# Routing a mixture of experts from token rows: h turned between the W_out blocks, logits taken from h, contiguous gather operands, products and choices in PSUM

### Which function is being tuned?

```
gl  = gelu(y_s) @ w_ssm_glu                      # 1024 -> 4096
y_a = gl[..., :2048] * sigmoid(gl[..., 2048:])
y_b = silu(layernorm(y)) @ w_conv_out            # 1024 -> 2048
m   = sigmoid(g_a) * y_a + sigmoid(g_b) * y_b
h   = x + m @ w_out                              # 2048 -> 2048

xn  = rmsnorm(h, norm_ffn_g)
lg  = xn @ w_router_group  + b_router_group      # 4 groups, the best one
le  = xn @ w_router_expert + b_router_expert     # 8 experts in it, the best two
gates = softmax over the two, times the group's softmax
h   = h + sum over the two experts of  gate * ((silu(xn @ gate_e) * (xn @ up_e)) @ down_e)
y   = rmsnorm(h, norm_final_g)
```

### What was edited?

1. `turn_tokens(g)` on PE stands between the W_out blocks: after the first block of turn i it turns the h of turn i-1 (12 transposes into banks 5 to 7) and adds that quarter to the router's logits, with tokens on the partitions and h as stationary operand (12 float32 matmuls of 36 columns into bank 4). The last of four stands behind the last block. The router's weights are multiplied by the norm's gain beforehand (a new 8 KB load on SP's queue and `wr_ready`).
2. DVE copies the turned rows (`token_rows`), ACT squares them with an accumulated sum (`token_squares`). The norm's factor is a column per token: root on ACT, with its table loaded ahead, and eight column operations. The logits are scaled by it. Column sums, xn channel-major, the logits' turning and the transposes of xn are gone.
3. ACT makes the gather's two sources straight from the rows of h: it reads them with 16 elements between neighbours, scales them and writes them with the channels in gather order; the gather's stationary operand is `k * P:(k + 1) * P`, contiguous. PE waits for the sources four k at a time. The gain is applied as xg is copied out.
4. In the choice of group and experts one operand of the large operations lies in PSUM (lg, lm, eq, o2, the slots' copy, iot).
5. The second expert's slots are 4, 5, 3 in place of 3, 4, 5; its gate and up loads are issued after `tok_t` and `logit_mm`, its down load after the gather. The h_keep transfers move from ACT's queue to SP's.
6. GLU: both products are made in PSUM, and the bank is given free after the second. `glu_products(2)` stands ahead of y. The eight scale operations of the layer norm go to ACT, as eight sigmoids and eight identities with scale and bias.
7. W_conv_out: all four operations of a half work on PSUM, and the bank is free after the last. Before W_out PE no longer waits for the last of them but before the data it needs.
8. Last stage: gain and scale are one DVE operation; POOL's multiplication and ACT's scaling are gone.
9. The loops of W_out on PE and ACT, and those of the GLU, W_conv_out and W_out on DVE, are written out.

```diff
-        V_PLAN, G_PLAN, GLU_PLAN, CO_PLAN, WO_PLAN, EXP_SLOTS = [2, 0], [1, 2, 0], [2, 0], [1, 2], [0, 1], ([2, 0, 1], [3, 4, 5])
+        V_PLAN, G_PLAN, GLU_PLAN, CO_PLAN, WO_PLAN, EXP_SLOTS = [2, 0], [1, 2, 0], [2, 0], [1, 2], [0, 1], ([2, 0, 1], [4, 5, 3])
...
+            sp.dma_start(at(GP, KD), i_["norm_ffn_g"][0].rearrange("(p k) -> p k", k=KD)).then_inc(sem("wr_in"), 16)
...
-            sp.wait_ge(sem("co_out1"), 1 + 2)
+            sp.wait_ge(sem("yb_done"), 1)
...
             expert_load(0, 0)
+            for j in range(NT):
+                sp.wait_ge(sem("hr_out"), 3 * NT + j + 1)
+                sp.dma_start(h_dram[j * TOK:(j + 1) * TOK, :], at(HROWS, NT, D, rows=TOK)[:, j, :]).then_inc(sem("h_out"), 16)
+            sp.wait_ge(sem("tok_t"), NT * 4)
+            sp.wait_ge(sem("logit_mm"), 1)
+            gate_up_load(1, 0)
             sp.wait_ge(sem("xg_act"), KD)
             sp.wait_ge(sem("xg_dve"), KD)
-            sp.wait_ge(sem("h_out"), 48)
-            expert_load(1, 0)
+            down_load(1, 0)
...
-            po.wait_ge(sem("back_in"), 32)
-            for j in range(NT):
-                po.wait_ge(sem("sum_done"), j + 1)
-                po.tensor_tensor(yg[:, j, 1, :], yg[:, j, 0, :], at(GF, D, rows=TOK), ALU.mult).then_inc(sem("gained"), 1)
...
+            wr = at(WR, KD, EG + EXPERTS)
+            def turn_tokens(g):
+                for j in range(NT):
+                    if g > 0:
+                        pe.wait_ge(sem("hr_out"), NT * (g - 1) + j + 1)
+                    for c in range(4):
+                        last = pe.transpose(pb[0:TOK, 5 + j, c * P:(c + 1) * P], ht[:, 4 * g + c, j * TOK:(j + 1) * TOK], ident)
+                    last.then_inc(sem("tok_t"), 1)
+                for k in range(4 * g, 4 * g + 4):
+                    for j in range(NT):
+                        last = mm(pb[0:TOK, 4, j * 36:(j + 1) * 36], ht[:, k, j * TOK:(j + 1) * TOK], wr[:, k, :],
+                                  k == 0 and j == 0, k == KD - 1 and j == NT - 1)
+                if g == 3:
+                    last.then_inc(sem("logit_mm"), 1)
+            for i in range(4):
                 for t in range(2):
                     pe.wait_ge(sem(f"wo_out{t}"), 1 + i)
+                    if i > 0 and t == 1:
+                        if i == 1:
+                            pe.wait_ge(sem("co_out1"), 1 + 2)
+                            pe.wait_ge(sem("wr_ready"), 1)
+                        turn_tokens(i - 1)
                     split_products(w_high, t, i * 2 + (WO_AT + t), KD, 256, m_high, m_low, [pb[:, 2 * t + c, 0:N] for c in range(2)],
-                                   *(m_ready if t == 0 else ()))
...
+                                   *(m_ready if t == 0 and i == 0 else ()))
+            for t in range(2):
+                pe.wait_ge(sem(f"wo_out{t}"), 1 + 4)
+            turn_tokens(3)
...
-            pe.wait_ge(sem("xnt_act"), 2 * NT * 4)
-            pe.wait_ge(sem("xnt_low"), NT * 4)
...
+                if k % 4 == 0:
+                    pe.wait_ge(sem("xnt_act"), 2 * NT * (k // 4 + 1))
+                    pe.wait_ge(sem("xnt_low"), NT * (k // 4 + 1))
...
-                        last = mm(pb[:, b, 0:N], parts[part][:, j, k::KD], oh[:, j, h * N:(h + 1) * N],
+                        last = mm(pb[:, b, 0:N], parts[part][:, j, k * P:(k + 1) * P], oh[:, j, h * N:(h + 1) * N],
...
-            act.activation(at(SQ, KC, CW), vp[:, :, 0:CW], ACT.Sigmoid).then_inc(sem("ln_act"), 1)
+            for func, out in ((ACT.Sigmoid, at(SQ, KC, CW)), (ACT.Identity, vp[:, :, 0:CW])):
+                if func == ACT.Identity:
+                    act.wait_ge(sem("ln_act"), 1 + KC)
+                for c in range(KC):
+                    act.activation(out[:, c, :], vp[:, c, 0:CW], func, scale=cv[:, c_lg + c:c_lg + c + 1],
+                                   bias=cv[:, c_lb + c:c_lb + c + 1]).then_inc(sem("ln_act"), 1)
...
+            def token_squares(g):
+                for j in range(NT):
+                    act.wait_ge(sem("hr_out"), NT * g + j + 1)
+                    if g > 0:
+                        act.wait_ge(sem("sq2"), NT * (g - 1) + j + 1)
+                    act.activation(at(XNT + 512 * j, 512, rows=TOK), hrows[:, j, g * 512:(g + 1) * 512], ACT.Square,
+                                   accum_out=at(SSQ, NT, 4, rows=TOK)[:, j, g:g + 1]).then_inc(sem("sq2"), 1)
+            for i in range(4):
                 for t in range(2):
...
+                    high(w_high, WO_PLAN[t], i + wo_fill[t], i * 2 + (WO_AT + t))
+                if i > 0:
+                    token_squares(i - 1)
+            act.activation(at(TMP, 1), ones[:, 0:1], ACT.Sqrt).then_inc(sem("root"), 1)
+            token_squares(3)
+            act.wait_ge(sem("var"), 2)
+            act.activation(at(RCOL + 2 * NT, NT, rows=TOK), at(RCOL + NT, NT, rows=TOK), ACT.Sqrt).then_inc(sem("root"), 1)
+            act.wait_ge(sem("r_col"), 1)
+            act.wait_ge(sem("sq2"), NT * 4)
+            for n in range(4 * NT):
+                g, j = divmod(n, NT)
+                turned = hrows[:, j, :].rearrange("q (p k) -> q k p", k=KD)[:, 4 * g:4 * g + 4, :]
+                scale = at(RCOL + 2 * NT + j, 1, rows=TOK)
+                part = slice(j * D + g * 512, j * D + (g + 1) * 512)
+                act.activation(at(XNT, NT * D, rows=TOK)[:, part].rearrange("q (k p) -> q k p", p=P), turned, ACT.Copy, scale=scale)\
...
             def glu_products(q):
                 dve.wait_ge(sem("block_done0"), glu_fill[1] + q + 1)
                 dve.wait_ge(sem("glub_out"), 1 + q + 1)
-                v.tensor_tensor(sb, pb[:, 0:4, 0:N], sb, ALU.mult).then_inc(sem("glua_out"), 1)
-                dve.wait_ge(sem("glua_out"), 1 + q + 1)
-                quad = bass.ds(q * 4, 4)
-                v.tensor_tensor(m_all[:, quad, :], sb, sg[:, quad, :], ALU.mult).then_inc(sem("glu_m"), 1)
+                quad = slice(4 * q, 4 * q + 4)
+                chain(v.tensor_tensor(pb[:, 0:4, 0:N], pb[:, 0:4, 0:N], sb, ALU.mult))
+                v.tensor_tensor(m_all[:, quad, :], pb[:, 0:4, 0:N], sg[:, quad, :], ALU.mult).then_inc(sem("glua_out"), 1)
...
-            for c in range(KC):
-                chain(v.tensor_scalar(vp[:, c, 0:CW], vp[:, c, 0:CW], cv[:, c_lg + c:c_lg + c + 1],
-                                      cv[:, c_lb + c:c_lb + c + 1], ALU.mult, ALU.add))
...
+            glu_products(2)
...
+                    total = pb[:, 4 * t:4 * t + 4, 0:N]
+                    dve.wait_ge(sem(f"block_done{CO_PLAN[t]}"), co_fill[t] + i + 1)
+                    chain(v.tensor_tensor(total, total, sg[:, KD + i * 8 + 4 * t:KD + i * 8 + 4 * t + 4, :], ALU.mult))
+                    chain(v.tensor_tensor(total, total, mf, ALU.add))
+                    ins = v.tensor_scalar(mh, total, 1.0, None, ALU.mult)
                     if t == 0:
                         chain(ins)
-                        chain(v.tensor_tensor(ml, mf, mh, ALU.subtract))
                     else:
                         ins.then_inc(sem("m_high"), 1)
                         dve.wait_ge(sem("m_high"), i + 1)
-                        v.tensor_tensor(ml, mf, mh, ALU.subtract).then_inc(sem("m_low"), 1)
-            chain.leave(2)
-            sums = at(SUMS, 2, N)
-            chain(v.memset(sums, 0.0))
+                    v.tensor_tensor(ml, total, mh, ALU.subtract).then_inc(sem(f"co_out{t}"), 1)
...
+            def token_rows(g):
+                for j in range(NT):
+                    dve.wait_ge(sem("tok_t"), NT * g + j + 1)
+                    v.tensor_copy(at(HROWS, NT, D, rows=TOK)[:, j, g * 512:(g + 1) * 512], pb[0:TOK, 5 + j, :]).then_inc(sem("hr_out"), 1)
+            for i in range(4):
+                residual(i, 0)
+                if i > 0:
+                    token_rows(i - 1)
+                residual(i, 1)
+            token_rows(3)
...
+            rev, iot = at(REV, EXPERTS, rows=TOK), pb[0:TOK, 2:4, 0:N]
+            chain(v.tensor_copy(rev, rev.bitcast(I32)))
+            dve.wait_ge(sem("iota_done"), 1)
+            dve.wait_ge(sem("wo_out1"), 1 + 4)
+            chain(v.tensor_copy(iot, at(IOT, SLOTS, rows=TOK).bitcast(I32).rearrange("p (h n) -> p h n", n=N)))
+            dve.wait_ge(sem("sq2"), NT * 4)
+            ss, vv, r, t_ = (at(RCOL + NT * n, NT, rows=TOK) for n in range(4))
+            chain(v.tensor_reduce(ss, at(SSQ, NT, 4, rows=TOK), AX, ALU.add))
+            chain(v.tensor_scalar(vv, ss, 1.0 / D, EPS, ALU.mult, ALU.add))
+            dve.sem_inc(sem("var"), 1)
+            dve.wait_ge(sem("root"), 3)
...
+            dve.sem_inc(sem("r_col"), 1)
...
+            chain(v.tensor_tensor(lg, pb[0:TOK, 4, 0:108].rearrange("p (j c) -> p j c", c=36), bc(r, 36), ALU.mult))
+            chain(v.tensor_tensor(lg, lg, at(RB, 36, rows=TOK).unsqueeze(1).to_broadcast([TOK, NT, 36]), ALU.add))
...
-                v.tensor_copy(xg[:, k, N:2 * N], pb[:, 5 + 2 * (k % 2), 0:N]).then_inc(sem("xg_dve"), 1)
```

(6 more changed lines are left out.)

234 lines of the change are left out of this document (71 added, 163 removed).

### What does the profiler show before the change?

One profiled execution on the slowest core, in us unless ns is written; L12 is line 12 of the kernel. 1 busy time (PEld: TensorE's weight loads), 2 busy tenths in 40 slices (PEclk: granted clock), 3 DMA queues, 4 the chain that ended last, 5 costly groups with the idle time before them and its releaser, 6 DMA issues.

```text
span 1440.0 us, 23546 instructions
## 1 busy us (share of the span) xinstructions
PE 1273.6 (88%) x9906; PEld 1164.2 (81%) x9906; DVE 614.4 (43%) x1061; ACT 380.4 (26%) x446; POOL 526.6 (37%) x167
## 2 busy tenths in 40 slices
PE   5898776999999899898998789999999999999920
PEld 4898776999999899898998487878778788788820
DVE  5992630688887624738123731111111111111136
ACT  5433232333233533322232511111111111111113
POOL 1657255556566567658575400000000000000013
PEclk9999998999999999999999889999999999999965
DMA  9878487454575333616456206999999999999973
GB/s 276 226 229 231 142 292 250 148 201 170 189 241 190 109 117 117 234 59 209 149 175 233 66 0 250 406 412 426 411 403 411 411 423 413 413 410 413 306 232 97
DMA packets 149524, 363.34 MB, mean 252 GB/s; under 512 B 30437, under 2 KB 119069, under 8 KB 133495
## 3 DMA queue, kind: packets, MB, share of 16 engines
q1 hardware_dynamic: 130061, 339.76, 63.7%
q10 hardware_dynamic: 18730, 18.01, 3.9%
q0 software_dynamic: 672, 4.72, 1.3%
HBM read 332.66 MB, written 29.80 MB: 252 GB/s over the span
## 4 chain that ended last, share of the span: by engine, by line
PE 63%; DMA 18%; DVE 6%; ACT 2%; issue 2%; ACTq 1%; SPq 1%; POOL 1%; DVEq 0%
PE pb L533 62%; DMA weights<-in_w_exp_up 8%; DMA arena<-in_w_exp_up 5%; DMA weights<-in_w_in 2%; DMA tab_keep<-arena 1%; DMA u_keep<-arena 1%; DMA arena<-slot_rows,arena 1%; ACTq L1002 1%; DMA arena<-tab_keep 1%; ACT w_high L947 1%; PE pb L922 1%; DVE arena L1861 1%; DVE arena L1869 1%; ACT arena L1020 0%; DVE y_full L1645 0%
## 5 line engine op out<-in xcount | busy, mean ns | idle before, releaser
L437 POOL TENSOR_TENSOR w_low<-weights,w_high 128x2048 fp32r<-128x2048 f32 x96 | 451.0, 4709 | 319.7 <-ACT w_high L947 289.6
L533 PE MATMUL pb<-arena 128*64 128x256 f32 (+7 forms) x2722 | 324.5, 328 | 41.8 <-ACT arena L1020 15.3
L533 PEld LDWEIGHTS pb<-arena 128*128 128x128 f32 (+5 forms) x2722 | 265.4, 171 | 97.1 <-issue 34.7
L947 ACT ACTIVATE w_high<-weights 128x2048 fp32r<-128x2048 f32 x96 | 183.3, 1918 | 423.7 <-PE pb L533 264.0
L485 POOL COPY arena<-arena 128x1024 f32 x31 | 32.5, 1049 | 479.1 <-PE pb L533 479.1
L533 PE MATMUL pb<-x_high,w_high 128*128 128x288 f32 x896 | 136.4, 307 | 17.3 <-ACT w_high L947 8.1
L533 PEld LDWEIGHTS pb<-x_high,w_high 128*128 128x128 f32 x896 | 127.5, 198 | 18.8 <-issue 11.1
L533 PE MATMUL pb<-x_low,w_high 128*128 128x288 f32 x896 | 130.0, 298 | 0.0
L533 PE MATMUL pb<-x_high,w_low 128*128 128x288 f32 x896 | 128.3, 296 | 0.7 <-POOL w_low L437 0.7
L533 PEld LDWEIGHTS pb<-x_low,w_high 128*128 128x128 f32 x896 | 124.1, 191 | 0.0
L533 PEld LDWEIGHTS pb<-x_high,w_low 128*128 128x128 f32 x896 | 122.1, 188 | 1.2 <-POOL w_low L437 1.2
(11 more groups left out here) (283 smaller groups left out, 1401.2 us busy)
## 6 DMA issues: line engine op xcount, KB each, us to landing
weights<-in_w_in SPq DMA_DIRECT2D x28, 2048.0 KB, 9.9
weights<-in_w_exp_gate SPq DMA_DIRECT2D x16, 2048.0 KB, 13.6
weights<-in_w_exp_up SPq DMA_DIRECT2D x16, 2048.0 KB, 17.9
weights<-in_w_exp_down SPq DMA_DIRECT2D x16, 2048.0 KB, 9.3
arena<-in_w_exp_gate SPq DMA_DIRECT2D x16, 2048.0 KB, 13.7
arena<-in_w_exp_up SPq DMA_DIRECT2D x16, 2048.0 KB, 18.1
arena<-in_w_exp_down SPq DMA_DIRECT2D x16, 2048.0 KB, 9.6
weights<-in_w_ssm_glu SPq DMA_DIRECT2D x8, 2048.0 KB, 8.0
```

What stands on the lines that cost most here:

```text
L437: po.tensor_tensor(w_low[:, o:o + 2048], weights[:, o:o + 2048], wh[:, half * 2048:(half + 1) * 2048], ALU.subtract)\
L533: return pe.matmul(out, lhsT, rhs, start=first, stop=last)
L947: act.activation(wh[:, half * 2048:(half + 1) * 2048], weights[:, s * SLOT + half * 2048:s * SLOT + (half + 1) * 2048], ACT.Copy)\
```

### How long did it take before?

| | us |
|---|---|
| median of 3 runs | 1444.01 |
| lowest and highest | 1440.1, 1448.59 |
| the profiled execution, its own time | 1441.66 |
| its span in the profile | 1440.0 |
| granted TensorE clock, mean of full speed | 0.948 |

### What was predicted before the run?

TensorE, busy 88% of the span, was taken as the bound, with its stands and slow matmuls to be gained; six terms and +0.4 us for an extra DMA sum to -47.4 us, from 1441.66 to 1394 us, range 1376 to 1412.

### Did it help?

Change in run time: -3.0%.

The changed kernel takes 1401.29 us (median of four runs, 1397.05 to 1403.66) where the kernel before, run beside it, takes 1442.87 (four runs, 1440.1 to 1448.59). The ratio is 0.9703, 95% interval 0.967 to 0.9735: faster by 3.0%. The profiled execution of the changed kernel took 1401.8 us, span 1400.0, so profile against profile the change is worth 40.0 us; the forecast was 47.4.

A forecast was written before the change was run, and what follows sets the result against it.

The forecast's parts named there:

- A: Whole kernel: the forecast itself holds, own range 1378 to 1406 us; chance 0.60.
- term 5: Experts: the second expert's gate and up loads leave before the gather, into an idle DMA stretch; -4.5 us.
- Term 2: W_out: three turns of h between blocks, each costing TensorE 36 x 0.116 = 4.2 us; +12.6 us.
- Term 3: Last W_out block to gather: 48.5 us falls to 24.7, the choice's operations at 0.28 us each; -23.8 us.
- Term 6: Last stage: GpSimd's multiplication and slow VectorE operations go, ScalarE copies leave the chain; -9.0 us.
- Term 1: GLU and W_conv_out: TensorE's stands of 6.02 and 4.21 us and long bursts go, another stand grows 1.4; -13.0 us.
- Term 4: Gather: contiguous weight loads quicken matmuls, ScalarE's strided reads at 1.06 us leave a 4.6 us stand; -10.1 us.
- rival B: Gather: its pace is not the stride's, so 43.5 us stay and the total is 1404 us; chance 0.12.
- D: Gather: ScalarE's strided reads take four times the plain ones, its saving is gone, total 1415 us; chance 0.07.
- rival E: Experts: early loads do not start early, SP standing behind an earlier wait; saving 0, total 1399 us; chance 0.06.
- Rival C: W_out: turns cost more, matmuls at 0.25 us each, 14.4 us more, total 1409 us; chance 0.10.
- Rival F: W_out: written-out loop makes TensorE fetch straight code, 0.075 us more a pair, total 1451 us; chance 0.03.

The follow-up runs named there:

- e8: Changed kernel with the third pair of GLU products put back behind y on VectorE: 1413.87 us, one run.
- e7: Changed kernel with the layer norm's scale and shift given back to VectorE, ScalarE taking one sigmoid: 1394.88 us, one run.
- e4: Changed kernel with all four turns of h and its logits placed behind the last W_out block: 1400.63 us, one run.
- e3: Changed kernel with the choice's small tables (logits, masks, slopes) in SBUF in place of PSUM: 1401.36 us, one run.
- e2: Changed kernel with the stride moved back from ScalarE's reads to TensorE's gather weight loads (every 16th column): 1413.39 us, one run.
- e1: Changed kernel with ScalarE reading h's channels in order, so the gathered columns hold other channels: 1394.47 us, one run.
- e10: Changed kernel with the high part made from the scaled copy, so ScalarE's strided read of h happens once: median 1394.52 us, ratio to the kernel before 0.9647.
- e5: Changed kernel with the second expert's gate and up loads put back behind the gather: median 1399.2 us, ratio to the kernel before 0.9684.
- e6: Changed kernel with the next expert's gate and up loads issued ahead of this one's down: median 1392.26 us, ratio to the kernel before 0.9638.
- e9: Changed kernel with the old last stage, GpSimd multiplying by the gain and ScalarE scaling: 1407.44 us, one run.

### Why was the prediction right, and where not?

The forecast of 1394 us missed the median by 7.3 us, inside its range, and the likeliest case, A, held; five of six terms had the right sign. That the sum came so near is in part luck: term 5 missed by 8.4 us and the unexplained 3.6 ahead of the GLU by 3.2, and terms 2, 3 and 6 missed by 5.8 the other way. Terms against the profiles of before and after:

| term | forecast | measured |
|---|---|---|
| ahead of the GLU | +0.4 | +3.6 |
| 1, GLU and W_conv_out | -13.0 | -13.3 |
| 2, turns in W_out | +12.6 | +10.0 |
| 3, to the gather | -23.8 | -24.6 |
| 4, gather | -10.1 | -8.2 |
| 5, experts | -4.5 | +3.9 |
| 6, last stage | -9.0 | -11.4 |
| sum | -47.4 | -40.0 |

The measured column is cut where the forecast cut, for terms 1 to 3 at the first GLU block, the start of W_out, the first residual operation and the gather; the 2.5 us by which the first two W_out bursts were too long before stand in term 1, as in the forecast.

- **Term 1** has the right size partly by luck. The order of the products does the work, as "glu_products(2) runs ahead of y" said (e8). The other half of that step, "the eight go to ACT", saves nothing (e7); it makes y 6.7 us later than in the kernel before and 6.1 later than in e7. The sixteen operations took 8.95 us, 8 forecast, and began 25.6 us after the first GLU block, as the one sigmoid had. The weight copy behind them began at 600.60, after 0.35 us in which it waited for its DMA, and PE came to the block that it feeds at 604.13 without a stand. In nine profiles with the same code the race on VectorE goes the other way and the stage takes 2.7 us more; the start of W_out is then 3.3 us later, so the -13.3 is the lucky side of that race, and about -10 what the code mostly gives. The 1.88 us stand ahead of W_conv_out, forecast to grow by 1.4 us, grew by 1.3 here and by 4.0 in those nine.
- **Term 2** was mis-sized: "36 x 0.116 = 4.2 us" a turn measured 3.29, 0.091 each, at the low bound. A transpose of the 12 takes 0.11 and a logit matmul 0.083; the row I had taken it from was of 72 columns, and these have 36. The three turns together are 9.9, as e4 shows from the other side.
- **Term 3** came to R+23.83 against the forecast's R+24.7. Its premise, one operand in PSUM for 0.27 us an operation, is what e3 tests: without it 3.6 us, less than the bound of eleven times 0.5.
- **Term 4**: the pace was the stride's (e2), rival B is out. The read at 1.06 us was right to the digit, although it came from a row of another function and length and the plain one measured 0.61 for its 0.52; D is out, and the stand came, 3.59 us for 4.6. What the step missed is the clock: it was 0.50 from 809 to 825, through the stand, and behind the stand a second stretch of 6.6 us ran at 0.24 us a matmul. I had one such stretch of 24 matmuls. This cost about 3 us, 27 matmuls at 0.24 in place of 0.132; e1 and e10 have neither the stand nor the second stretch.
- **Term 5** is the step that failed. "into an idle DMA stretch" was right, the loads left at 789.5, so rival E's mechanism did not happen; its price did. The gain was argued from the transfers' volume and from PE's idle time, but not followed down SyncE's queue to what is issued next. There the down weights' wait holds everything behind it, 25.3 us behind the first expert's first matmul where it was 23.8 before, so what was loaded early was only waited for later (e5). The capped 7.2 us were there, and more, but another edit gets them (e6). Of the +3.9, 1.5 us are the first 64 matmuls at a lower clock (8.65 us against 7.13) and 0.8 the waits for weights; most siblings have 491 to 493, 1 to 3 above before, so part of it differs from one execution to the next.
- **Term 6** was too small by 2.4. The stage itself gave 9.4 (e9), of 9.0; the rest came ahead of it.
- Rival C is out at 3.29 us a turn. Rival F is out: W_out, written out, keeps 108.00 of 108 us busy.

Left open: what makes executions differ by 5 us ahead of the GLU, and why the granted clock is low in the first expert in some of them (e2 above all) and not in others.

### What carries over to other kernels?

The early load brought nothing here because the queue that issued it did not get to the next ones earlier: follow the queue past the load that is moved, to its next wait, and issue first what has its buffer free. A DMA share near 1.00 does not prove that the rate binds; here a change of order settled it. The strided access was paid by whichever engine made it, TensorE or ScalarE, so make it once, on the engine that waits least, and copy from there in order.

### What did the runs show that I had not expected?

- The VectorE operation of 256 elements at 0.42 or 4.73 us, by whether GpSimd's 4.6 us subtraction began before it or not: a race of tenths of a microsecond worth 4.3 us on VectorE and 2.7 on the stage. An operation on one column took 4.06 us in the same way (e9).
- With the DMA share at 0.99 to 1.00 in both, 411 GB/s became 420 by order alone, and PE's last idle 0.9 us in 61 went.
- 3.6 us saved on the way to the gather came back in full as a stand for ScalarE (after against e3), and 10 us of turns moved from one stage to the next with no change in the total (e4): two edits that look large in the diff and are worth nothing by themselves until what they wait for moves.
